# The two heads of a pair alternate in the prompt attention of a hybrid decoder step

**Trace summary.** The page is one execution under the profiler, slowest core; times in us unless marked ns, Lnnn a source line. Parts: engine busy times, 40 slices in busy tenths (PEclk is TensorE's granted clock), DMA queues, the critical chain, the costliest instruction groups (busy, mean ns, idle before and its releaser), DMA issues. The chain is left out here.

```text
span 2640.0 us, 48926 instructions
## 1 busy us (share of the span) xinstructions
PE 2526.8 (96%) x19049; PEld 2340.0 (89%) x19049; DVE 1665.8 (63%) x2866; ACT 1040.1 (39%) x1681; POOL 15.3 (1%) x45
## 2 busy tenths in 40 slices
PE   6999999899999899999999999998999979999998
PEld 4998999798776899899999999988878659999997
DVE  6772783564665688358568538637457567864864
ACT  4441352332352355235345325424135434542532
POOL 0000000000000000000000000000000000000000
PEclk8999999998999899999999999999989989999999
DMA  7246336522113223643332453463211322232331
GB/s 254 89 139 209 115 91 196 156 73 68 49 52 102 89 64 91 197 147 90 87 91 80 153 174 95 140 211 105 61 52 49 111 84 65 80 87 81 95 91 65
DMA packets 398241, 285.66 MB, mean 108 GB/s; under 512 B 18273, under 2 KB 396439, under 8 KB 397702
## 3 DMA queue, kind: packets, MB, share of 16 engines
q1 hardware_dynamic: 397676, 283.36, 35.4%
q10 hardware_dynamic: 410, 0.18, 0.0%
HBM read 271.71 MB, written 11.79 MB: 107 GB/s over the span
## 5 line engine op out<-in xcount | busy, mean ns | idle before, releaser
L347 PE MATMUL PS<-f_xH,f_wqH 128*128 128x288 f32 x2224 | 659.2, 296 | 3.3 <-issue 3.0
L347 PE MATMUL PS<-f_xL,f_wqH 128*128 128x288 f32 x2224 | 656.1, 295 | 0.0
L347 PE MATMUL PS<-f_xH,f_wqL 128*128 128x288 f32 x2224 | 654.0, 294 | 0.0
L347 PEld LDWEIGHTS PS<-f_xH,f_wqH 128*128 128x128 f32 x2224 | 416.7, 187 | 6.3 <-issue 5.4
L347 PEld LDWEIGHTS PS<-f_xH,f_wqL 128*128 128x128 f32 x2224 | 418.8, 188 | 0.0
L347 PEld LDWEIGHTS PS<-f_xL,f_wqH 128*128 128x128 f32 x2224 | 417.6, 188 | 0.0
L347 PE MATMUL PS<-f_actH,f_wqH 128*128 128x288 f32 x1408 | 323.6, 301 | 1.3 <-DVE f_wqL L964 1.3
L347 PE MATMUL PS<-f_actL,f_wqH 128*128 128x288 f32 x1408 | 315.3, 295 | 0.0
L347 PE MATMUL PS<-f_actH,f_wqL 128*128 128x288 f32 x1408 | 315.2, 295 | 0.0
L723 DVE SCALAR_TENSOR_TENSOR xT<-PS,modT,xT 128x288 f32<-128x288 f32 (+1 forms) x80 | 41.4, 517 | 365.7 <-PE PS L347 365.7
L347 PEld LDWEIGHTS PS<-f_actH,f_wqH 128*128 128x128 f32 x1408 | 230.1, 189 | 27.0 <-issue 25.0
(11 more groups left out here) (504 smaller groups left out, 4564.2 us busy)
## 6 DMA issues: line engine op xcount, KB each, us to landing
wslot<-in_ffn_w_in SPq DMA_DIRECT2D x176, 512.0 KB, 5.0
masks<-in_w_mod SPq DMA_DIRECT2D x42, 1536.0 KB, 6.8
wslot<-in_ffn_w_out SPq DMA_DIRECT2D x64, 384.0 KB, 4.0
wslot<-in_w_in SPq DMA_DIRECT2D x44, 512.0 KB, 4.8
wslot<-in_ffn_w_out SPq DMA_DIRECT2D x64, 320.0 KB, 3.3
setup<-in_w_mod SPq DMA_DIRECT2D x6, 1536.0 KB, 12.8
wslot<-in_w_out SPq DMA_DIRECT2D x16, 512.0 KB, 4.1
dec<-in_cache_attn_k SPq DMA_DIRECT2D x16, 384.0 KB, 4.1
```

The costliest lines, as they stand in the source:

```text
L347: ins = e.matmul(outs[j], w, x_hl[j][part], start=(start and w is wh and part == 0), stop=(stop and w is wl), skip_group_check=True)
```

**Timings so far.**

- time, median of 3: 2649.2 us
- profiled execution, its own time: 2641.75 us
- its span: 2640.0 us
- TensorE busy: 2526.8 us (96%)
- VectorE busy: 1665.8 us (63%)
- ScalarE busy: 1040.1 us (39%)
- mean granted TensorE clock: 0.977
- from 662 to 764 us (within the attention stage, layer one): TensorE, VectorE, ScalarE busy: 99.91, 69.94, 48.77 us

**Computes.**

```python
x (512 prompt tokens) and x (8 x 8 sample tokens), D_MODEL = 1024, DEPTH = 2, float32
per layer:
  x += 1/2 * gate1 * SwiGLU_1(mod(rms(x)))
  proj = mod(rms(x)) @ w_in -> SSD, GLA and attention inputs
  x += gate2 * concat(SSD, GLA, attention) @ w_out
  x += 1/2 * gate3 * SwiGLU_2(mod(rms(x)))
then a final rmsnorm

attention (6 heads of 64; 3 patterns (window, stride) = (128,1), (512,4), (2048,16), 129 keys each):
  s = einsum(q, k[strided]) * 64**-0.5, masked to the past
  lse = logsumexp(s);  p = exp(s - lse);  o = einsum(p, v)
  out = sum over patterns of softmax(lse over patterns) * o[pattern]
```

**Modification.** Units are numbered so that the two heads of a pair alternate over the query tiles. An even step issues the scores of two units, then the values of two units with their products alternating, then one turn; an odd step has only a turn. `values` comes one step later for the even unit.

```diff
--- before.py
+++ after.py
@@ -1692,6 +1692,10 @@
             def lows(d, h):
                 return d + 1 if h == 0 else DT + 1 + d + 1
             NU = AH * NCH
+
+            def unit(u):
+                return 2 * (u // (2 * NCH)) + u % 2, u // 2 % NCH
+
             scale = AD ** -0.5
             nmax, rsum = small[:, 0:NU], small[:, NU:2 * NU]
 
@@ -1944,15 +1948,15 @@
                         ins.then_inc(sem("gla_new_local"), 1)
 
                     def scores(u):
-                        h, i = divmod(u, NCH)
+                        h, i = unit(u)
                         r = slice((h % 2) * AD, (h % 2 + 1) * AD)
                         if u >= 2:
-                            e.wait_ge(sem("neg_scores"), u - 1)
+                            e.wait_ge(sem("neg_scores"), u if u % 2 == 0 else u - 1)
                         e.matmul(PS[:, 4 + u % 2, 0:(i + 1) * P], aqT[r, h // 2, i * P:(i + 1) * P],
                                  akT[r, h // 2, 0:(i + 1) * P], start=True, stop=True).then_inc(sem("scored"), 1)
 
                     def turn(u):
-                        i = u % NCH
+                        _, i = unit(u)
                         e.wait_ge(sem("p_ready"), u + 1)
                         if u >= 1:
                             e.wait_ge(sem("pt_kept"), u)
@@ -1961,17 +1965,19 @@
                         ins.then_inc(sem("pt_turned"), 1)
 
                     def values(u):
-                        h, i = divmod(u, NCH)
-                        r = slice((h % 2) * AD, (h % 2 + 1) * AD)
-                        e.wait_ge(sem("pt_kept"), u + 1)
-                        if u >= 1:
+
+                        _, i = unit(u)
+                        e.wait_ge(sem("pt_kept"), u + 2)
+                        if u >= 2:
                             e.wait_ge(sem("o_kept"), u)
-                        if u == CIN_AT - 3:
+                        if u == CIN_AT - 4:
                             turn_cin()
                         for s in range(i + 1):
-                            ins = e.matmul(PS[r, 7, 0:P], av[:, s, h * AD:(h + 1) * AD], PT[:, u % 2, s, :],
-                                           start=(s == 0), stop=(s == i))
-                        ins.then_inc(sem("o_done"), 1)
+                            for v in (u, u + 1):
+                                h, _ = unit(v)
+                                ins = e.matmul(PS[(h % 2) * AD:(h % 2 + 1) * AD, 7, 0:P], av[:, s, h * AD:(h + 1) * AD],
+                                               PT[:, v % 2, s, :], start=(s == 0), stop=(s == i))
+                        ins.then_inc(sem("o_done"), 2)
 
                     def first_groups(h):
 
@@ -2026,12 +2032,13 @@
                             for m in range(ATT_FROM - 2, ATT_FROM):
                                 e.wait_ge(kept_by[m], kept_no[m])
                             e.wait_ge(sem("gla_new"), 2)
-                        if s < NU:
+                        if s < NU and s % 2 == 0:
                             scores(s)
+                            scores(s + 1)
+                        if 0 <= s - 4 < NU and s % 2 == 0:
+                            values(s - 4)
                         if 0 <= s - 2 < NU:
                             turn(s - 2)
-                        if 0 <= s - 3 < NU:
-                            values(s - 3)
 
                 def keep(e, n, on_scalar):
 
@@ -2092,7 +2099,7 @@
                         high(d, 1)
 
                     def exps(u):
-                        w = (u % NCH + 1) * P
+                        w = (unit(u)[1] + 1) * P
                         e.wait_ge(sem("neg_max"), u + 1)
                         if u >= 2:
                             e.wait_ge(sem("pt_turned"), u - 1)
@@ -2187,7 +2194,8 @@
                         for t in SILU_AT.get(s, ()):
                             e.wait_ge(sem("conv_done"), CONV_ORDER.index(t) + 1)
                             e.activation(xc[:, t, :], xc[:, t, :], ACT.Silu)
-                        if 0 <= s - 3 < NU:
+                        if 0 <= s - 4 < NU and s % 2 == 0:
+                            o_copy(s - 4)
                             o_copy(s - 3)
 
                 @block.vector
@@ -2481,16 +2489,16 @@
                             after_group(n)
                         if s < NU:
                             negate(s)
-                        if 0 <= s - 2 < NU:
-                            keep_pt(s - 2)
-                        if s in (1, 4):
-                            gla_norm(s // 4)
                         if s == CIN_AT:
                             e.wait_ge(sem("gla_stored"), 16 * 2 * GH)
                             e.wait_ge(sem("cin_turned"), 1)
                             e.tensor_copy(Us[:, :, :, 0:CONV - 1],
                                           PS[:, 7, 0:CT * NC3].rearrange("p (c b r) -> p c b r", c=CT, b=NB))\
                                 .then_inc(sem("cin_kept"), 1)
+                        if 0 <= s - 2 < NU:
+                            keep_pt(s - 2)
+                        if s in (1, 4):
+                            gla_norm(s // 4)
                         if conv_of(s) is not None:
                             taps(conv_of(s))
             scope.close()
```

**After the run.** Run time went down by 1.1%.

The changed kernel takes 2616.37 us, the median of four runs (2609.64 to 2621.52), against 2645.43 us (2637.44 to 2649.76) of the kernel before beside it: 29.1 us less, ratio 0.9889 with a 95% interval of 0.9859 to 0.9918. The forecast was 2636 us, with a range of 2618 to 2652 us.

A forecast was written before the change was run, and what follows sets the result against it. TensorE was taken to bound the kernel: 6.3, 6.3 and 4 us saved make 16.6 us a layer, less 8 and perhaps 2 us of waits, net 6.6, 13 in all. Predicted 2636 us, 8 chances in 10 of 2618 to 2652 us.

The forecast's parts named there:

- two heads in different halves of the array overlap: Attention stage: side by side, a pair's heads overlap on TensorE, saving 6.3 us on values and 6.3 us on scores a layer.
- a pair loses two changes of operation: TensorE in the attention stage: each pair saves two changes, about 0.17 us each, 4 us over twelve pairs.
- waits for VectorE return some 10 us a layer: Attention stage: four weight splits a layer cost 8 us; later turns of P and convolution states perhaps another 2 us.
- The way to the other side: Attention stage: VectorE, about 75% busy, limits nearly every pair; all lose 2 us, kernel about 2660 us; slower given 0.09.
- Four waits for VectorE's negation: Steps with a weight split: scores wait for the odd step's negation, 1.6 to about 2.3 us each, 8 us a layer.

**Why the prediction was wrong.**

The direction was right and the size was not: 13 us less were forecast, and 29.1 us less were measured (2616.4 us, just below the stated 2618 to 2652 us; ratio 0.9889, interval 0.9859 to 0.9918). The traces put 25.6 us of gain in the two attention stages, now 120.7 and 120.6 us instead of 132.9 and 134.0 us. The main cause is that TensorE, which bounds these stages, does the same products in less time, by overlap in the halves of its array and, nearly as much, by fewer changes of the array's shape (how many of its rows and columns an operation uses). At full clock four pairs of units cost it 41.9 us busy before and 35.7 us after, of which some 1.6 us are stretches at the lower clock (0.96 over 39.58 us): 7.8 us less, 23 us a layer.

**That two heads in different halves of the array overlap, worth 12.6 us a layer: right.** Scores of two heads against 512 keys take 1.13 us where one head's took 1.12 us. Eight value products of a pair take 1.09 us where four of one head took as long. Four pairs of units have 20 value products of 0.22 us and scores of 2560 columns at 0.21 us for 128; half of both is 4.3 us, 12.8 us a layer. With the values put between the two scores, the way from the scores to the turn grew by 2.9 us over four pairs, of which some 0.8 us are one more change of shape in each. The stages then took 132.7 and 135.6 us and the kernel 2647.5 us, beside 2642.4 us of the kernel before; a lower clock, 0.90 and 0.88 instead of 0.94, has a part in that. The Trainium skill, TensorEngine Tiling (Array Packing), Key Properties, states that different tiles of the array can execute weight loads and products in parallel; the traces agree, with 1.13 us against 1.12 us.

**That a pair loses two changes of operation at 0.17 us, 4 us a layer: this is the step that failed, a term mis-sized.** The size of one change was about right (weight loads pause 0.16 to 0.17 us), but not how many are saved. What costs is a change of the array's shape. A step before went dense products (128 by 128), scores (64 by 128), the turn, which is the transposes of P (128 by 128), value products (128 by 64), dense products: four changes, eight for two steps. After, an even step goes dense, scores, values, turn, dense with three, since the turn and the dense products have one shape and follow each other with no gap; the odd step has only the turn and needs none. Five changes are gone and not two: 5 x 12 x 0.17 = 10 us a layer in the place of 4 us, 12 us more in all. The stages together gained 25.6 us against the 13 us forecast; the two smaller misses below, less waiting and a lower clock, nearly cancel. Over four pairs five changes each are 3.4 us, and with the overlap's 4.3 us it makes 7.7 us of the 7.8 us measured.

Two runs show it apart from the overlap. With the kernel before and only its values put ahead of its turn, one change less in a step, the stages shrank from 132.9 and 134.0 us to 129.7 and 129.6 us with nothing overlapping (TensorE busy 4.1 us less in layer one, and 24 x 0.17 is 4.1), though the total, 2639.6 us beside 2642.4 us, is not resolved (ratio 0.9969 to 1.0011). With the changed kernel and only its turn put between scores and values, a pair of steps grew by 0.19 us, the stages from 120.7 and 120.6 us to 123.8 and 125.2 us, part of it by a lower clock, and the kernel took 2625.2 us beside 2645.3 us of the kernel before. The new numbering of the units alone gave 2646.3 us beside 2645.3 us, so it has no part in the gain. The same page of the Trainium skill states under Key Properties that changing the tiling mode, and not merely the tile, drains TensorE; by that rule the gaps should stand where the shape changes and not between turn and dense products, and the trace agrees: 0.16 to 0.17 us there, none here. In the next stage five operations of one shape follow one another without a gap as well; where weight loads pause 0.18 us there between two operations of one shape, the products start without delay.

**That waits for VectorE return some 10 us a layer: about right, but a part of it is clock and not waiting.** Four waits for VectorE's negation, which comes behind its split of a weight unit, take 7.3 us a layer; 8 us were forecast. With the smaller ones TensorE's idle time in layer one rose from 3.2 to 11.3 us, 8 us. The clock, which the prediction left out, fell too: of layer one's stage, 0.97 was granted before and 0.94 after, which over 132.9 and 120.7 us is about 4.0 and 7.2 us, 3 us more lost. Saved 23, returned 8 and 3, leaves 12 us, and 12.2 us were measured in layer one.

**The way to the other side, that VectorE becomes the limit in nearly every pair: it did not come, but there is something in it.** VectorE was busy 69.9 of the 102 us from 662 to 764 us before, 69% (75% was put there), and 30.2 of 39.6 us in four pairs after. Pairs without a split run with no wait for it but for 0.8 us before the stage's last values. With VectorE's negation put ahead of the split the 7.3 us of waits vanished and 4.8 us returned as waits for its copy of the turned P; the stages got 3.9 and 4.0 us shorter than in the changed kernel, some 1.4 us of it by the clock (0.95 instead of 0.94). That kernel took 2610.2 us beside 2642.4 us of the kernel before, a gain that the times do not tell apart from the changed kernel's (ratio 0.9864, interval 0.9829 to 0.9899). So the order of VectorE's work in the split steps costs some 4 us a layer, not the 7.3 us that the waits add up to.

**What to carry to other kernels.**

Where small products of different shapes stand between large ones, count the changes of shape as well as the columns: each cost about 0.17 us here, and having five fewer in a pair of steps was worth some 10 us a layer, nearly as much as the overlap itself (12.8 us). Products that use separate row or column halves should be neighbours in the instruction stream, even if that needs a second bank free at once and so a wait. A wait on another engine is worth less than its length when that engine has the same work to do a moment later: of 7.3 us some 4 us could be had here.

**What was unexpected of the hardware.**

The overlap of value products in the two column halves does not need strict alternation. With all of one head's products issued ahead of all of the other's, blocks of two products for each half took 0.67 us in the place of 0.66 us alternating, blocks of three 1.14 in the place of 0.88 us, blocks of four 1.58 in the place of 1.09 us. In the block of four the records fall into two series with a step of 0.11 us, and the second starts 0.49 us behind the first, when three of the first head's eight records have not started. So products of the other half seem to start ahead of ones that stand before them in the program, by about two products; which record belongs to which head is inferred from the step, and how it is done the runs do not show.

With the same 7.3 us in four waits, the mean granted clock of layer one's stage was 0.94 in the changed kernel and 0.90 with the values between the two scores (0.88 in layer two). In the changed kernel one of these waits was followed by a stretch at 0.50, the 1.2 GHz level, and another of the same 1.57 us was not. Why is open. The windows behind both in the changed kernel, with length, busy time of TensorE, its weight loads, VectorE, ScalarE and GpSimd, granted clock, DMA share and GB/s:

```profile
695.90:697.90 2.00, 2.00 (x11) 2.00 (x10) 1.90 (x6) 0.83 (x3) 0.00 (x0) 0.50 0.90 312
...
734.90:736.90 2.00, 2.00 (x17) 1.96 (x16) 1.75 (x7) 1.78 (x5) 0.00 (x0) 1.00 1.07 375
```
